# Differential heads: image tokens' gates by one level of Strassen's recursion, seven half-block products a set of four units, all sums on GpSimd

### What is the reference?

```python
h = rms_norm(x, norm_g[l]) * (1 + sc[:, None]) + sh[:, None]
hc = rms_norm(ctx, norm_g[l]) * (1 + sc_c) + sh_c
qa, ka, va, ga, qb, kb, vb, gb, qn, kn, vn, gn = split_proj(h @ w_in[l])
...
def diff_attend(q, k, v, lam):
    s = jnp.einsum('bqhmd,bkhmd->bhmqk', q, k).astype(jnp.float32) * (q.shape[-1] ** -0.5)
    p = jax.nn.softmax(s, axis=-1)
    a = (p[:, :, 0] - lam * p[:, :, 1]).astype(v.dtype)
    return jnp.einsum('bhqk,bkhd->bqhd', a, v)
...
ya = (rms_norm(oa, diff_subln[l]) * (1 - lam_init)).reshape(b, s, A_W) * jax.nn.silu(ga)
yb = ... * jax.nn.silu(gb)
yn = ... * jax.nn.silu(gn)
```

### What does the change do?

The image tokens' gates are made in sets of two blocks of 128 columns by 512 tokens. Each of the eight sets of a layer (16 in all) is a 2 by 2 by 2 block product in Winograd's form of Strassen's recursion: seven products of 128 columns, 256 tokens and a depth of 512, in quanta of one unit each, (1, 2), (6), (7, 5) and (3, 4). GpSimd makes four sums of the tokens (`T0` to `T3`) for each set, four sums of the weights (`M0` to `M3`) for every second set, and seven additions of the products. ScalarE copies the products of every quantum from bank 7 to `X`, and a set is stored by one DMA. The context tokens' gates are products as before, in quanta of their own. The statistics move to a free part of the constants, and two signals are renamed. The core of the diff, in which the functions that only changed their place are left out:

```diff
@@ -1304,26 +1304,63 @@
     flat = ps[:].rearrange("p b n -> p (b n)")
     st, rb, ro = w["st"], w["rb"], w["ro"]
     hT, raw, spill = gates["hT"], gates["raw"], gates["spill"]
+    M, T, X = gates["weights"], gates["tokens"], gates["products"]
     units = [(t, h) for t in tiles for h in range(AH)]
     n = len(units)
     nk = [NT if t < XT else CT for t, h in units]
     ng = [-(-k // 4) for k in nk]
-    TB, GB = 6, 7
+    TB, GB, HALF = 6, 7, BANK // 2
     R_AT, O_AT = ps[:, TB, 0:P], ps[:, TB, P:2 * P]
 
 
-    pieces = [(4 * c + b, lo, hi) for c in range(2) for group in (gates["pieces"][0:2], gates["pieces"][2:])
-              for b in range(4) for lo, hi in group]
-    quanta = []
-    for i, (b, lo, hi) in enumerate(pieces):
-        if hi - lo == BANK:
-            quanta += [[(i, k) for k in range(4)], [(i, k) for k in range(4, KC)]]
-        else:
-            quanta.append([(i, k) for k in range(KC)])
+    sets, quanta = [], []
+    for c in range(2):
+        for f in (0, 2):
+            for lo in (0, BANK):
+                j = len(sets)
+                sets.append((c, f, lo))
+                quanta += [[(j, 1), (j, 2)], [(j, 6)], [(j, 7), (j, 5)], [(j, 3), (j, 4)]]
+        if len(tiles) > XT:
+            quanta += [[("context", 4 * c + b)] for b in range(4)]
     assert len(quanta) == n
-    done_by = {i: s for s, q in enumerate(quanta) for i, k in q if k == KC - 1}
-    chunk_ends = [max(i for i, p in enumerate(pieces) if p[0] // 4 == c) for c in range(2)]
-    chunk_begins = [min(i for i, p in enumerate(pieces) if p[0] // 4 == c) for c in range(2)]
+    products = [use for q in quanta for use in q]
+    made = {use: i for i, use in enumerate(products)}
+    kept_with = {use: q for q, together in enumerate(quanta) for use in together}
+    items = [use for use in products if use[0] == "context" or use[1] == 4]
+    chunk_of = [use[1] // 4 if use[0] == "context" else sets[use[0]][0] for use in products]
+    chunk_begins = [chunk_of.index(c) for c in range(2)]
+    chunk_ends = [max(i for i, e in enumerate(chunk_of) if e == c) for c in range(2)]
+
+
+    def sums_of(j):
+
+        if j == 0:
+            return ["T0", "M0", "M1", "T1", "T3", "M2", "M3", "T2"]
+        return ["T0", "T3"] + (["M0", "M1", "M2"] if j % 2 == 0 else []) + ["T1"] + (["M3"] if j % 2 == 0 else []) + ["T2"]
+
+    sums = [(j, name) for j in range(len(sets)) for name in sums_of(j)]
+    summed = {use: i + 1 for i, use in enumerate(sums)}
+
+    def weight_sum(j, name):
+        return S["gate_sums"](summed[j - j % 2, name])
+
+    def token_sum(j, name):
+        return S["gate_sums"](summed[j, name])
+
+    def blocks(j):
+
+        c, f, lo = sets[j]
+        view = pr.view(i0 + c)
+        A = [[view[:, 4 * kk:4 * kk + 4, (f + i) * P:(f + i + 1) * P] for kk in range(2)] for i in range(2)]
+        B = [[hT[:, 4 * kk:4 * kk + 4, lo + i * HALF:lo + (i + 1) * HALF] for i in range(2)] for kk in range(2)]
+        return A, B
+
+    def raw_stored(eng, item):
+
+        for e in range(2):
+            stored = len(range(e, item, 2))
+            if stored:
+                eng.wait_ge(*S[f"gate_spilled_{e}"](16 * stored))
 
 
     def groups_of_act(i):
@@ -1369,11 +1406,16 @@
     with nc.Block() as block:
         @block.sync
         def _(sp):
-            for i, (b, lo, hi) in enumerate(pieces):
-                sp.wait_ge(*S["gate_kept"](i + 1))
-                sp.dma_start(spill[:, b, lo:hi], raw[:, i % 2, 0:hi - lo]).then_inc(*S[f"gate_spilled_{i % 2}"].inc(16))
-                if i in chunk_ends:
-                    pr.load(sp, i0 + chunk_ends.index(i) + SLOTS)
+            for item, (j, x) in enumerate(items):
+                if j == "context":
+                    sp.wait_ge(*S["gate_kept"](kept_with[j, x] + 1))
+                    sp.dma_start(spill[:, x, SEQ:SEQ + CTX], raw[:, x % 2, 0:CTX]).then_inc(*S[f"gate_spilled_{item % 2}"].inc(16))
+                else:
+                    c, f, lo = sets[j]
+                    sp.wait_ge(*S["gate_added"](7 * (j + 1)))
+                    sp.dma_start(spill[:, 4 * c + f:4 * c + f + 2, lo:lo + BANK], raw).then_inc(*S[f"gate_spilled_{item % 2}"].inc(16))
+                if made[j, x] in chunk_ends:
+                    pr.load(sp, i0 + chunk_ends.index(made[j, x]) + SLOTS)
 
         @block.tensor
         def _(pe):
@@ -1430,35 +1472,57 @@
                         if b == len(kt) - 1:
                             mm.then_inc(*S["o_ready"].inc())
 
-            def project(part):
-                for i, k in part:
-                    b, lo, hi = pieces[i]
-                    c = b // 4
-                    if k == 0:
-                        if i in chunk_begins:
-                            pr.arrived(pe, i0 + c)
-                        if i:
-                            pe.wait_ge(*S["gate_kept"](i))
-                    mm = pe.matmul(ps[:, GB, 0:hi - lo], pr.view(i0 + c)[:, k, b % 4 * P:(b % 4 + 1) * P], hT[:, k, lo:hi],
-                                   start=(k == 0), stop=(k == KC - 1))
-                    if k == KC - 1:
-                        mm.then_inc(*S["gate_done"].inc())
-                        if i in chunk_ends:
-                            pe.wait_ge(*S["gate_done"](i + 1))
-                            pe.sem_inc(pr.spent, 1)
+            def gate_product(use, ks):
+                i, (j, x), q = made[use], use, kept_with[use]
+                half = quanta[q].index(use)
+                out = ps[:, GB, half * HALF:(half + 1) * HALF]
+                if ks[0] == 0:
+                    if i in chunk_begins:
+                        pr.arrived(pe, i0 + chunk_of[i])
+                    if half == 0 and q:
+                        pe.wait_ge(*S["gate_kept"](q))
+                if j == "context":
+                    view = pr.view(i0 + chunk_of[i])
+                    left, right, depth = view[:, :, x % 4 * P:(x % 4 + 1) * P], hT[:, :, SEQ:SEQ + CTX], KC
+                else:
+                    A, B = blocks(j)
+                    left, right = {1: (A[0][0], B[0][0]), 2: (A[0][1], B[1][0]), 3: (M[3], B[1][1]), 4: (A[1][1], T[1]),
+                                   5: (M[0], T[0]), 6: (M[1], T[1]), 7: (M[2], T[2])}[x]
+                    depth = KC // 2
+                    if ks[0] == 0 and x in (3, 5, 6, 7):
+                        pe.wait_ge(*weight_sum(j, {5: "M0", 6: "M1", 7: "M2", 3: "M3"}[x]))
+                    if ks[0] == 0 and x in (4, 5, 6, 7):
+                        pe.wait_ge(*token_sum(j, {5: "T0", 6: "T1", 7: "T3", 4: "T2"}[x]))
+                for k in ks:
+                    mm = pe.matmul(out, left[:, k, :], right[:, k, :], start=(k == 0), stop=(k == depth - 1))
+                if ks[-1] == depth - 1:
+                    mm.then_inc(*S["gate_done"].inc())
+                    if i in chunk_ends:
+                        pe.wait_ge(*S["gate_done"](i + 1))
+                        pe.sem_inc(pr.spent, 1)
+
+            def project(q, lo, hi):
+                at = 0
+                for use in quanta[q] if q < n else ():
+                    depth = KC if use[0] == "context" else KC // 2
+                    ks = [k for k in range(depth) if lo <= at + k < hi]
+                    if ks:
+                        gate_product(use, ks)
+                    at += depth
+
+            def depth(q):
+                return sum(KC if j == "context" else KC // 2 for j, x in quanta[q]) if q < n else 0
 
             for s in range(-1, n + 1):
-                part = quanta[s + 1] if s + 1 < n else []
-                third = len(part) // 4
-                cuts = [part[0:third], part[third:3 * third], part[3 * third:]]
                 if s >= 3 and s % 2 == 1:
                     weighted(s // 2 - 1)
                 if s + 1 < n:
                     scores(s + 1)
+                cuts = ((0, 2), (2, 4), (4, 4)) if depth(s + 1) == KC // 2 else ((0, 2), (2, 6), (6, KC))
                 for g in range(3):
                     if s >= 1 and g < ng[s - 1]:
                         transposes(s - 1, g)
-                    project(cuts[g])
+                    project(s + 1, *cuts[g])
             weighted(n // 2 - 1)
 
         def keep_group(eng, i, g):
@@ -1491,12 +1555,18 @@
                     act.wait_ge(*S["o_scaled"](pair - 1))
                 act.activation(ro[:, pair % 2, :], ps[:, TB, 0:2 * P], ACT.Copy).then_inc(*S["kept_act"].inc())
 
-            def keep_gate(i):
-                b, lo, hi = pieces[i]
-                act.wait_ge(*S["gate_done"](i + 1))
-                if i >= 2:
-                    act.wait_ge(*S[f"gate_spilled_{i % 2}"](16 * (i // 2)))
-                act.activation(raw[:, i % 2, 0:hi - lo], ps[:, GB, 0:hi - lo], ACT.Copy).then_inc(*S["gate_kept"].inc())
+            def keep_products(q):
+                (j, x), two = quanta[q][0], len(quanta[q])
+                act.wait_ge(*S["gate_done"](made[quanta[q][-1]] + 1))
+                if j == "context":
```

(114 more changed lines are left out.)

### What does the profiler show before the change?

How to read it: one execution, slowest core, us unless ns; L and a number is a source line. 1 busy time by engine, 2 the same in 40 slices (tenths; PEclk the granted TensorE clock), 3 DMA queues, 4 the chain that set the end, 5 groups by cost and what they waited for, 6 DMA issues and landing times. The chain is left out here.

```text
span 3652.5 us, 53885 instructions
## 1 busy us (share of the span) xinstructions
PE 3533.3 (97%) x20756; PEld 2540.0 (70%) x20756; DVE 2282.5 (62%) x4223; ACT 1269.1 (35%) x2394; POOL 1044.2 (29%) x981
## 2 busy tenths in 40 slices
PE   7999998999999999989999999999998999999999
PEld 4656556789754655567897468555655588888888
DVE  4277454765675377557656661675548777894488
ACT  3255434632632255446426221674232311001100
POOL 2400064666541400256665330002224200000000
PEclk9999999999999999999999999999999999999999
DMA  5101142001112101110011221000000377552254
GB/s 199 49 18 42 59 153 93 2 8 52 37 61 92 50 18 41 61 36 1 1 47 49 88 74 58 3 22 24 24 24 19 113 273 264 184 179 98 92 184 161
DMA packets 142267, 279.01 MB, mean 76 GB/s; under 512 B 5728, under 2 KB 50784, under 8 KB 139584
## 3 DMA queue, kind: packets, MB, share of 16 engines
q1 hardware_dynamic: 114848, 221.89, 17.5%
q10 hardware_dynamic: 25872, 47.71, 3.7%
q0 software_dynamic: 1296, 5.97, 0.4%
HBM read 231.52 MB, written 44.04 MB: 75 GB/s over the span
## 5 line engine op out<-in xcount | busy, mean ns | idle before, releaser
L1003 PE MATMUL ps<-ring,hT 128*128 128x512 f32 (+3 forms) x1296 | 375.8, 446 | 9.6 <-DVE nrm_b L1184 4.4
L1003 PEld LDWEIGHTS ps<-ring,hT 128*128 128x128 f32 x1296 | 217.9, 191 | 145.9 <-issue 122.9
L1544 DVE TENSOR_REDUCE stat_a<-ps 128x1 f32<-128x1280 f32 (+1 forms) x144 | 190.7, 1365 | 153.9 <-PE ps L1388 153.9
L1442 PE MATMUL ps<-hT,ring 128*128 128x512 f32 (+1 forms) x640 | 280.2, 551 | 0.0
L1753 POOL TENSOR_TENSOR P_b<-P_b,stat_b 128x1280 f32<-128x1280 f32 (+1 forms) x108 | 227.8, 2130 | 174.6 <-DVE stat_b L1769 135.6
L2842 ACT ACTIVATE hid<-hid 128x1024 f32<-128x1024 f32 x32 | 33.8, 1057 | 482.5 <-DVE hid L2889 427.7
L1484 ACT ACTIVATE YT<-ps,stat_a 128x1280 f32<-128x1280 f32 (+1 forms) x144 | 176.5, 1231 | 25.4 <-DVE stat_a L1544 25.4
L2669 PE MATMUL ps<-Y 128*128 128x256 f32 x768 | 171.1, 379 | 0.9 <-DVE Y L2654 0.5
L1528 POOL COPY rb_a<-stat_a 128x64 f32<-128x64 f32 x72 | 14.6, 236 | 538.8 <-DVE YT L1557 538.8
L2669 PEld LDWEIGHTS ps<-Y 128*128 128x128 f32 x768 | 145.8, 190 | 21.3 <-issue 1.5
L1413 PEld LDWEIGHTS ps<-const,YT 128*128 128x128 f32 x656 | 71.6, 142 | 97.3 <-issue 86.5
(11 more groups left out here) (612 smaller groups left out, 8141.8 us busy)
## 6 DMA issues: line engine op xcount, KB each, us to landing
ring<-in_w_up SPq DMA_DIRECT2D x16, 2048.0 KB, 9.1
ring<-down_sums SPq DMA_DIRECT2D x16, 2048.0 KB, 8.3
ring<-in_w_in SPq DMA_DIRECT2D x14, 2048.0 KB, 8.1
ring<-in_w_down SPq DMA_DIRECT2D x12, 2048.0 KB, 7.9
adaw_b<-in_w_ada SPq DMA_DIRECT2D x16, 1024.0 KB, 5.2
ring<-in_w_out SPq DMA_DIRECT2D x6, 2048.0 KB, 7.9
Wd<-in_w_down ACTq DMA_DIRECT2D x11, 1024.0 KB, 7.3
down_sums<-Wd ACTq DMA_DIRECT2D x11, 1024.0 KB, 7.2
```

Of the source, the lines that this page charges most:

```text
L1003: mm = pe.matmul(ps[:, bank(n), 0:hi - lo], hT[:, k, t * P:(t + 1) * P], w[:, k, lo:hi], start=(k == 0), stop=(k == KC - 1))
L1442: mm = pe.matmul(ps[:, GB, 0:hi - lo], pr.view(i0 + c)[:, k, b % 4 * P:(b % 4 + 1) * P], hT[:, k, lo:hi], start=(k == 0), stop=(k == KC - 1))
L1544: dve.tensor_reduce(st[:, i % 4, m:m + 1], scored_at(i, m), AX, ALU.max, negate=True)\
```

### How fast was the old version?

| what | value |
|---|---|
| median of 3 runs | 3651.17 us (3649.71 to 3651.17) |
| the profiled execution's own span | 3652.5 us |
| TensorE busy | 3533.3 us (97% of the span) |
| VectorE busy | 2282.5 us (62%) |
| ScalarE busy | 1269.1 us (35%) |
| GpSimd busy | 1044.2 us (29%) |
| granted TensorE clock, mean | 0.992 |
| the products of the gates (line 1442), records / busy | 640 / 280.2 us |

### Faster or slower?

New time over old: 1.0043, so close to no change.

The changed kernel takes 3665.69 us (median of 4 runs, 3664.54 to 3669.88), the kernel before 3651.17 us beside it. The ratio is 1.0043, 95% interval 1.0031 to 1.0056: slower by 14.5 us. The forecast was 3635 us, faster.

A forecast was written before the change was run, and what follows sets the result against it. TensorE was taken to set the pace; 27 us saved, less 3 us for both stages' first sums, 6 for late sums and context units, 2 for ScalarE and VectorE, gave 16 us gain: 3635 us, range 3623 to 3656.

The forecast's parts named there:

- 27 were forecast: Sixth product's quantum: narrower products save TensorE 1.7 us a set, 27 us in sixteen sets.
- for ScalarE's added copies and for VectorE beside a busy GpSimd: Deduction of 2 us from the gain, for ScalarE's added copies and VectorE running beside a busy GpSimd.
- busy 37.7 us of 50: Attention of the differential heads: VectorE busy 37.71 us in a 50 us stretch, TensorE 49.91.
- also holds the weighted sum: Sixth product's step: with the weighted sum there, VectorE's two 1.48 us reductions and the exponentials should still fit behind it.
- The sizes of GpSimd's token sums: GpSimd, each set: four token sums of 1,024 elements, about 2.3 us each.
- The 6 us allowed for late sums: Deduction of 6 us from the gain, for late GpSimd sums and the short context units.
- The additions were forecast at 0.72 us: GpSimd, each set: seven additions of 0.72 us, within near 19 us of work in 29.5.
- The named way to the other side: GpSimd sums at 2.08 us per 512 elements: sets about 32 us, TensorE waits 3 us each, near 3670 us; slower 0.10.

### Why was the prediction wrong?

The prediction said 3635 us, 16 us faster; measured were 3665.7 us, 14.5 us slower. The main cause is that GpSimd's new sums of tokens and weights shut VectorE's combination of the two softmax maps out of SBUF. With the same sums and additions cut to eight elements each, and everything else of the change kept, the kernel took 3640.4 us, 25 us less, and the combination had its old length. The balance is 10 us of gain where 27 were forecast, and 25 us of harm from GpSimd's elements where 2 were.

- **The path.** The prediction allowed 2 us "for ScalarE's added copies and for VectorE beside a busy GpSimd". This is the step that failed: those 2 us were 25. The 128x512 combination went from 0.75 to 1.32 us on average and up to 2.8 us; the two of one unit, 1.68 us when nothing is beside them, took 4.75 us beside a token sum and a weight sum. VectorE was read as busy 37.7 us of 50, which looked like slack. But its maxima, its copy of transposed blocks and its combination stand in one order, each with TensorE at its other end, so a delay of 3 us in it reached TensorE, in a set with weight sums, as three waits of 1.1 to 1.6 us.
- **Why these operations and no others.** Reductions and copies from PSUM kept their times (1484 ns before and 1482 after, 424 and 425 ns for the copy of 256), and so did a reciprocal with one operand in SBUF (0.15 us). Only the operations with two operands in SBUF grew: the combination, and the multiplication of one column before it, from 0.22 to 0.43 us on average and up to 1.35. GpSimd's instruction grew when it came second (a weight sum from 1.27 to 1.80 us). With each sum split into short instructions the combination fell to 0.91 us and its longest from 2.82 to 1.52 us. The Trainium skill, "SBUF — State Buffer", section "SBUF: two separate sides", states it as a rule: VectorE with two SBUF inputs and a GpSimd instruction that reads SBUF take one shared port pair as an exclusive lock for a whole instruction, "not a bandwidth split". The traces here agree in all three points: which operations grew, that either engine can be the one that waits, and that the wait lasts to the end of the other's instruction (the 1.35 us multiplication ended at 384.70 us, the token sum beside it at 384.68).
- **Where it hurt.** Not in proportion to the work. A step is the time from one unit's scores to the next one's. Three times in each layer a run of token and weight sums without a gap lay over two combinations: these two steps took 7.1 to 7.6 and 10.2 to 10.4 us, against 6.3 and 7.8 us without GpSimd's work (8.6 where the second falls on gates of context tokens), up to 3.9 us a time and some 21 us in six. The other sets lost 0.3 to 0.7 us. With the weight sums alone cut, GpSimd's busy time fell by 34 us, against 233 us with all its new sums and additions cut, and VectorE's by 23 us of 64; the kernel took 3648.2 us, and 17 of the 25 us were back, although a 128x512 combination still took 1.20 us on average. The seven additions a set cost nothing: with all sums cut the kernel took 3640.5 us with whole additions and 3640.4 with small ones.
- **The same load in the kernel before.** Put there with nobody waiting for its results, and for the context tokens' units too, it also lengthened VectorE's operations (the 128x512 combination to 1.08 us, the multiplication to 0.84), and that kernel went from 3650.4 to 3675.7 us. But only some 9 of these 25 us lay in the steps. The rest came at the ends of the two stages, where GpSimd was late and the next stage's first products waited 7.6 and 4.2 us instead of 1.4. So it confirms that the load is enough to lengthen the combination; that the totals agree is chance.
- **The gain.** The prediction took all of 27 us of TensorE's work as time, because the sixth product's step "also holds the weighted sum" and should cover VectorE. TensorE's busy time did fall by 25 us, but with GpSimd's work cut only 10 us were in the time, and in steady state the step fell from 8.57 to 7.82 us, not by 1.7. The weighted sum begins in the PSUM bank of the last transposes and must wait for VectorE's copy of it, 1.0 to 1.1 us after them. Before, a product of the gates filled that time; the sixth product is cut into two parts that are used up before, and TensorE waited 0.61 us and more. Two unread products put there, which added 11.8 us to TensorE's busy time, left the time at 3639.7 us. The work taken away had partly been free.
- **What held.** The sizes of GpSimd's token sums (2.35 us for 1,024 elements, forecast 2.3), TensorE's saved work (25 us, forecast 27), and that no product waited for a sum: the trace after has no wait of the gates' products for GpSimd. The 6 us allowed for late sums were not spent. The additions were forecast at 0.72 us and took 1.00 us on average, but cost nothing. The named way to the other side had nearly the right time, 3670 us, by the wrong mechanism: slow sums for which TensorE waits. That was luck, the more so as its own numbers lead further: sets of 32 us where TensorE had 29.5 are 2.5 us in each of 16, 40 us, and so about 3691 us.
- **What stays open.** With GpSimd's work cut, the step of the sixth product was about 0.75 us shorter in 14 of the 16 sets, 10.6 us (in the first set of each layer it took 5.92 us in both kernels), but one step at the start of each stage took 7.6 to 7.7 us instead of 6.3, which was not followed. Between first scores and last weighted product the two stages are 4.0 and 3.4 us shorter than before in the profiled runs, so some 2 to 3 of the 10 us came from outside them. In the changed kernel it is 15.9 us in the stages and 10.2 in the span. Nor is it shown why GpSimd's load cost the steps of the kernel before only 9 us and those of the changed one 25, although VectorE's busy time grew by 82 us there and by 62 here: the order of GpSimd's work and the lengths of the steps both differ.

### What carries over to other kernels?

Work given to GpSimd is not free because GpSimd is idle: look at which VectorE instructions read two operands in SBUF, even short ones, how long one GpSimd instruction is beside them, and whether several follow each other without a gap; one long run over a short, ordered VectorE operation can cost more than many spread ones. When a load without a reader is used as a test, see in which stretches its time appears, and not only the total: GpSimd can also be late at the end of a stage. Before counting saved TensorE work as time, find what that work was covering: the last piece of filler between two uses of a PSUM bank is worth nothing when it is removed. Splitting the GpSimd work shortens each lockout, but it lengthens the work, and then its results can be late.

### What did the runs show of the hardware?

- A token sum of 1,024 elements as four instructions took 3.2 us (796 ns each on average) instead of 2.35 us as one, both beside a busy VectorE. Additions of 256 elements in the same kernel took 636 ns at their shortest group, so four would be 2.54 us; the rest may be the lockout in the other direction, which was not measured apart.
- After a wait of 3.37 us TensorE was granted 0.50 of its clock, the lower of its two levels (1.2 GHz), for the stretch from 390 to 392 us, and four narrow records took 2.05 us instead of 1.03. In the changed kernel, with waits of 1.57 and 1.37 us between 384 and 393 us, it stayed at 1.00. A late sum is so paid twice.
